# Softmax attention of a two-layer kernel: fp32r score products, columns taken first, lambda and silu moved

## The chip, the cores and the metric

One core of one Trainium2 chip runs the whole program. The metric is the device time of one execution in microseconds, as the median of three runs.

## What is computed

The program computes two transformer layers on 512 tokens of width 1024. The part around the change is the first half of layer one: a projection of the normed rows (with 16 meta tokens ahead of them), a gated linear attention, a differential softmax attention, and the output projection.

```python
dq, dk, dv, gq, gk, gv, gr, zf, zb = jnp.split(xn @ w_in, splits, axis=-1)
lam = exp(sum(lq1 * lk1)) - exp(sum(lq2 * lk2)) + lam_init
# 4 heads, each with two parts (c) of 64 dimensions; 512 + 16 keys
s = jnp.einsum('bqhcd,bkhcd->bhcqk', q, k)
p = jax.nn.softmax(s, axis=-1)
a = p[:, :, 0] - lam * p[:, :, 1]
da = rmsnorm(jnp.einsum('bhqk,bkhv->bqhv', a, v), subln_w) * (1.0 - lam_init)
go = rmsnorm(gla(...), gla_norm_w) * jax.nn.silu(gr)
h = h + jnp.concatenate([da, go], axis=-1) @ w_out
```

The expert layer (PEER) and the second layer follow; the change leaves their lines alone.

## The kernel before, in words

All order is written out by hand: each phase is a block with one program per engine, semaphores join the engines, and a block ends when every engine has ended its program. The 8 PSUM banks are `bank[:, b, :]`, 512 fp32 columns each. A large product is made as three fp32r products (hi x hi, lo x hi, hi x lo; `split_products`, L208 to L212). ScalarE rounds a value to `hi` and the difference `lo` is made on VectorE (for activations) or GpSimd (for weight slabs: L192 `round_hi`, L198 `take_lo`). Weights come through a ring of four slabs, loaded by SyncE (L186) as soon as GpSimd frees a raw slab.

**`phase_project_1`** (from L491) makes eight column blocks of the projection in the order zT, gq, gk, gv, q, k, v, gr, with the linear attention worked in between. VectorE takes gr out of the banks (`take(gr_b)`, L927), between the outputs 0 to 3 and 4 to 7 of the linear attention (`take_output`, L922).

**`phase_diff_attention`** (from L932) has three stretches.
The first makes ready: ScalarE squares `mix_g` (L981), takes silu of `gr` (L984), a square root (L986) and the exp for lambda (L988); VectorE reduces the squares (L1066), makes the sums of lambda from four rows that SyncE has just loaded (L976, L1070 to L1074), and only then takes the columns of q and k out of the banks (L1087, L1091, L1093). TensorE turns them by transposes (L1014, four banks in use, so those of k wait for the copies of q).
The second is a loop of 16 turns, one for a head and 128 queries. Its order on each engine, with r the turn:

- TensorE: scores of part 0 as soon as the exp of part 0 of turn r-1 is done, scores of part 1 as soon as that of part 1 is done (L1031 to L1038; each is one fp32 product of 512 keys, L1035, and one of 16 keys, L1037, and each of these leaves two MATMUL records); then the transposes of turn r-2 (L1043, L1045); then the output product of turn r-3 (L1055, L1057).
- VectorE: takes the output of turn r-4 (L1105); maximum of part 0 (L1113); reciprocals and the difference `a` of turn r-1 (L1127 to L1130); maximum of part 1; one unit of the linear attention's norm (`weigh_linear`, L1080, and for every fourth also L1083).
- ScalarE: copies of the transposes of turn r-3 (L995, L996); exp of part 0; exp of part 1 (L1003).

The third is the rounds 16 to 19 of the same loop, in which the last turns run out.

**`phase_mix_out`** (from L1170) turns `mix_g` and `mix` into columns (`TurnColumns`, L1139: transposes L1149, hi L1155, lo L1160) and multiplies by `w_out`. Before its first product stand, on ScalarE, the squares of `mix` (L1224), the hi of four column tiles, the root (L1229) and then the rounding of the weight slabs.

Of the kernel before, what the change touches and what calls it, by code (L numbers as in the profile page):

```python
# [490 lines left out]
def phase_project_1(nc, bank, const, io, life):  # L491


    with ExitStack() as ctx:
# [19 lines left out]
                 "k_taken", "a_done", "a_taken", "kv_done", "kv_taken", "states", "o_done", "o_taken")  # L514
        S = {n: s.sem(n) for n in names}
        ident = const[:, CONSTS["ident"][0]:CONSTS["ident"][1]]
# [52 lines left out]
        def _(sp):  # L569
# [14 lines left out]
            for b in blocks[2:]:  # L584
                gemm.on_sync(sp, b)
# [8 lines left out]
        def _(act):  # L594
# [67 lines left out]
            round_to(gr_b["slab0"] + SLOTS - 1)  # L662

# [144 lines left out]
        def _(dve):  # L808
# [118 lines left out]
            take(gr_b)  # L927
            for u in range(4, 8):
                take_output(u)


def phase_diff_attention(nc, bank, const, io, life):  # L932


    with ExitStack() as ctx:
        s = Scope(nc, ctx, "da")
        q, k, km, v, vm, mix, mix_g, gr = (life[n] for n in ("q", "k", "k_m", "v", "v_m", "mix", "mix_g", "gr"))
        qT = s.sb("qT", [P, DA_HEADS, T])
        kT = s.sb("kT", [P, DA_HEADS, TM])
        norm_w, sq = s.sb("norm_w", [P, GLA_DV]), s.sb("sq", [P, NT * GLA_HEADS, GLA_DV])  # L940
# [6 lines left out]
        lam_in = s.sb("lam_in", [P, 4, DA_DIM])  # L947
        lam_prod = s.sb("lam_prod", [P, 2, DA_DIM])
        lam_sum, lam = s.sb("lam_sum", [P, 2]), s.sb("lam", [P, 2])
        in_landed = s.sem("in_landed")  # L950
        cols_ready, w_landed = s.sem("cols_ready"), s.sem("norm_w_landed")
        squared, mean, rooted, gated = s.sem("squared"), s.sem("mean"), s.sem("rooted"), s.sem("gated")
        tp, lam_exp, lam_done = s.sem("transposed"), s.sem("lam_exp"), s.sem("lam_done")
# [16 lines left out]
        O_BANK, M_BANK, W_BANK = 4, 5, 6  # L970
        block = s.block()

        @block.sync
        def _(sp):
            for n, name in enumerate(("da_lambda_q1", "da_lambda_k1", "da_lambda_q2", "da_lambda_k2")):
                sp.dma_start(lam_in[:, n, :], io[name].to_broadcast([P, DA_DIM])).then_inc(in_landed, 16)  # L976
            sp.dma_start(norm_w[:, :], io["gla_norm_w"].to_broadcast([P, GLA_DV])).then_inc(w_landed, 16)

        @block.scalar
        def _(act):  # L980
            act.activation(sq[:, :, :].rearrange("p (t h) v -> p t h v", t=NT),  # L981
                           mix_g[:, :, :].rearrange("p t (h v) -> p t h v", h=GLA_HEADS), ACT.Square)\
                .then_inc(squared, 1)
            act.activation(gr[:, :, :], gr[:, :, :], ACT.Silu).then_inc(gated, 1)  # L984
            act.wait_ge(mean, 1)
            act.activation(root[:, :], ss[:, :], ACT.Sqrt).then_inc(rooted, 1)  # L986
            act.wait_ge(lam_done, 1)
            act.activation(lam[:, :], lam_sum[:, :], ACT.Exp).then_inc(lam_exp, 1)  # L988
# [19 lines left out]
        def _(pe):  # L1008
            def columns(n, src):

                if n >= 4:
                    pe.wait_ge(cols_ready, n - 3)
                for t in range(NT):
                    last = pe.transpose(bank[:, n % 4, t * P:(t + 1) * P], src(t), ident)  # L1014
                last.then_inc(tp, 1)

            for hd in range(DA_HEADS):
                columns(hd, lambda t: q[:, t, hd * P:(hd + 1) * P])
            for hd in range(DA_HEADS):
                columns(DA_HEADS + hd, lambda t: k[:, t, hd * P:(hd + 1) * P])  # L1020
            for hd in range(DA_HEADS):
                last = pe.transpose(bank[:, 4, hd * META:(hd + 1) * META], km[:, hd * P:(hd + 1) * P],
                                    ident[0:META, 0:META])
            last.then_inc(tp, 1)
            pe.wait_ge(cols_ready, 2 * DA_HEADS + 1)
            for r in range(len(turns) + 3):
                if r < len(turns):
                    hd, t = turns[r]
                    for c in range(2):
                        u = 2 * r + c  # L1030
                        if r:  # L1031
                            pe.wait_ge(exped, u - 1)
                        cc = slice(c * DA_DIM, (c + 1) * DA_DIM)
                        b = pair(r, c)
                        pe.matmul(bank[:, b, :], qT[cc, hd, t * P:(t + 1) * P], kT[cc, hd, 0:BANK],  # L1035
                                  start=True, stop=True)
                        pe.matmul(bank[:, b + 1, 0:TM - BANK], qT[cc, hd, t * P:(t + 1) * P],  # L1037
                                  kT[cc, hd, BANK:TM], start=True, stop=True).then_inc(scored, 1)  # L1038
# [23 lines left out]
        def _(dve):  # L1062
            chain = Chain(dve, vec)

            dve.wait_ge(squared, 1)
            chain(dve.tensor_reduce(ss[:, :], sq[:, :, :], AX.X, ALU.add))  # L1066
            dve.tensor_scalar(ss[:, :], ss[:, :], 1.0 / GLA_DV, EPS, ALU.mult, ALU.add).then_inc(mean, 1)
            dve.wait_ge(in_landed, 16 * 4)
            for n in range(2):
                chain(dve.tensor_tensor(lam_prod[:, n, :], lam_in[:, 2 * n, :], lam_in[:, 2 * n + 1, :], ALU.mult))  # L1070
            dve.tensor_reduce(lam_sum[:, :], lam_prod[:, :, :], AX.X, ALU.add).then_inc(lam_done, 1)
            dve.wait_ge(lam_exp, 1)
            chain(dve.tensor_tensor(lam[:, 0:1], lam[:, 1:2], lam[:, 0:1], ALU.subtract))
            chain(dve.tensor_scalar(lam[:, 0:1], lam[:, 0:1], -LAM_INIT, None, ALU.add))  # L1074
# [10 lines left out]
            for hd in range(DA_HEADS):  # L1085
                dve.wait_ge(tp, hd + 1)
                dve.tensor_scalar(qT[:, hd, :], bank[:, hd % 4, :], DA_DIM ** -0.5, None, ALU.mult)\  # L1087
                    .then_inc(cols_ready, 1)
            for hd in range(DA_HEADS):
                dve.wait_ge(tp, DA_HEADS + hd + 1)  # L1090
                dve.tensor_copy(kT[:, hd, META:TM], bank[:, hd % 4, :]).then_inc(cols_ready, 1)  # L1091
            dve.wait_ge(tp, 2 * DA_HEADS + 1)
            dve.tensor_copy(kT[:, :, 0:META],  # L1093
                            bank[:, 4, 0:DA_HEADS * META].rearrange("p (h m) -> p h m", m=META))\
                .then_inc(cols_ready, 1)

            dve.wait_ge(w_landed, 16)
            dve.wait_ge(rooted, 1)
            dve.wait_ge(gated, 1)
            chain(dve.reciprocal(root[:, :], root[:, :]))  # L1100
# [15 lines left out]
            for r in range(len(turns) + 4):  # L1116
# [15 lines left out]
                if r < len(turns):  # L1132
                    maximum(r, 1)
                    weigh_linear(r)
# [4 lines left out]
class TurnColumns:  # L1139
# [6 lines left out]
    def on_tensor(self, pe, ks):  # L1146
        for k in ks:
            for t in range(NT):
                last = pe.transpose(self.bank[:, k, t * P:(t + 1) * P], self.source(k, t), self.ident)  # L1149
# [1706 lines left out]
```

## Time and profile before

| | us |
|---|---|
| runs shown | 2702.55, 2706.24, 2708.90; median 2706.24 |
| the profiled execution: its own time | 2705.44 |
| its span, first to last instruction | 2703.3 |
| TensorE busy | 2614.3 (97%) |
| VectorE, ScalarE, GpSimd busy | 1552.1, 924.3, 1010.2 |

A start in the trace is in microseconds from the first instruction. A MATMUL record's length holds the way through the array, so the distance between two starts, not the length, is the pace. PEclk is the share of 2.4 GHz that was granted. A "<-" in brackets names what ended an engine's idle time. DVE is VectorE, ACT ScalarE, POOL GpSimd, PE TensorE, PEld its weight loads, SP SyncE.

### The profile page before, as it was taken

The page shows a single profiled execution, that of the slowest core. Times are in us where ns is not written, and L with a number is a line of the kernel's source. Part 1 is how long each engine was busy: PE and PEld are TensorE (multiplying, and loading weights), DVE is VectorE, ACT ScalarE, POOL GpSimd, SP SyncE. Part 2 cuts the span into 40 slices and gives each one's busy share as a digit, 9 for nine tenths or more (in the row PEclk, how much of TensorE's full clock was granted, in tenths as well). Part 3 has the DMA queues.
Part 4 walks back from the last instruction along what each step waited for, and adds up shares of the span by engine and source line. Part 5 has one row for each costly group of instructions (what it writes and reads, how often), then busy time and mean ns, then how long its engine had stood idle before and what let it go on. Part 6 is the DMA issues. An engine that isn't in the chain of part 4 may idle for free.

```text
span 2703.3 us, 33587 instructions
## 1 busy us (share of the span) xinstructions
PE 2614.3 (97%) x12573; PEld 2126.9 (79%) x12573; DVE 1552.1 (57%) x3298; ACT 924.3 (34%) x1434; POOL 1010.2 (37%) x615
## 2 busy tenths in 40 slices
PE   8998889999999999999999999999999999999997
PEld 7776678888888888888888888877977777788886
DVE  4234736999688522226888888844984445433322
ACT  4222523333344322223333333443234532322222
POOL 4220020389888888505777777110240000000000
PEclk9997999999999999999999999999999999999999
DMA  4200136845656766658999999832332123233331
GB/s 155 71 25 4 57 108 214 247 121 140 148 129 191 192 146 147 142 172 315 361 354 365 355 360 359 274 98 75 82 86 55 40 79 132 78 96 99 96 99 63
DMA packets 330944, 427.85 MB, mean 158 GB/s; under 512 B 58720, under 2 KB 246912, under 8 KB 330272
## 3 DMA queue, kind: packets, MB, share of 16 engines
q1 hardware_dynamic: 271392, 358.39, 41.2%
q0 software_dynamic: 59392, 67.34, 10.2%
q8 instruction: 100, 1.64, 0.2%
q14 instruction: 60, 0.49, 0.1%
HBM read 362.59 MB, written 63.05 MB: 157 GB/s over the span
## 4 chain that ended last, share of the span: by engine, by line
PE 80%; DVE 3%; ACT 2%; issue 1%; ACTq 0%; DVEq 0%
PE bank L208 25%; PE bank L211 25%; PE bank L212 25%; DVE s_wl L2476 1%; PE bank L1642 1%; PE bank L2414 1%; PE bank L1625 1%; PE bank L2389 0%; PE bank L2372 0%; PE bank L2412 0%; ACT s_wh L2158 0%; PE bank L460 0%; DVE s_score L2527 0%; DVE s_best L2523 0%; ACT L2174 0%
## 5 line engine op out<-in xcount | busy, mean ns | idle before, releaser
L1681 DVE TENSOR_TENSOR pe_wl<-pe_raw,pe_wh 128x1024 fp32r<-128x1024 f32 x272 | 353.8, 1303 | 381.7 <-ACT pe_wh L1541 365.9
L1471 POOL DMA_INDIRECT scratch_sums<-pe_pick,pe_cell_u x256 | 430.3, 1681 | 78.1 <-issue 77.8
L208 PE MATMUL bank<-pe_xh,pe_wh 128*128 128x512 f32 x1152 | 453.2, 393 | 1.4 <-DVE pe_xl L437 1.3
L212 PE MATMUL bank<-pe_xh,pe_wl 128*128 128x512 f32 x1152 | 448.6, 389 | 0.0
L211 PE MATMUL bank<-pe_xl,pe_wh 128*128 128x512 f32 x1152 | 448.5, 389 | 0.0
L1541 ACT ACTIVATE pe_wh<-pe_raw 128x1024 fp32r<-128x1024 f32 x272 | 288.0, 1059 | 323.9 <-PE bank L212 290.9
L2476 DVE TENSOR_TENSOR s_wl<-s_raw,s_wh 128x1024 fp32r<-128x1024 f32 x143 | 193.1, 1351 | 285.0 <-ACT s_wh L2158 283.6
L208 PE MATMUL bank<-pe_wh,pe_hh 128*128 128x512 f32 x768 | 303.7, 396 | 0.0
L211 PE MATMUL bank<-pe_wl,pe_hh 128*128 128x512 f32 x768 | 303.7, 396 | 0.0
L212 PE MATMUL bank<-pe_wh,pe_hl 128*128 128x512 f32 x768 | 303.7, 395 | 0.0
L208 PEld LDWEIGHTS bank<-pe_xh,pe_wh 128*128 128x128 f32 x1152 | 216.4, 188 | 46.2 <-issue 1.2
L212 PEld LDWEIGHTS bank<-pe_xh,pe_wl 128*128 128x128 f32 x1152 | 216.2, 188 | 45.6
L211 PEld LDWEIGHTS bank<-pe_xl,pe_wh 128*128 128x128 f32 x1152 | 216.5, 188 | 43.0
L1553 ACT ACTIVATE pe_a_out<-bank 128x512 f32<-128x512 f32 x128 | 76.5, 598 | 478.0 <-PE bank L212 430.9
L1513 POOL DMA_INDIRECT pe_a_own<-scratch_hidden,pe_cell_u x128 | 180.6, 1411 | 140.3 <-DMA scratch_hidden<-pe_a_out 100.6
L2158 ACT ACTIVATE s_wh<-s_raw 128x1024 fp32r<-128x1024 f32 x143 | 149.9, 1049 | 164.2 <-PE bank L212 164.2
L208 PE MATMUL bank<-s_xh,s_wh 128*128 128x512 f32 (+2 forms) x536 | 192.8, 360 | 7.4 <-DVE s_wl L2476 4.5
L1504 POOL DMA_INDIRECT pe_v_rows<-in_peer_v,pe_row_u x128 | 157.0, 1226 | 110.1 <-DVE b1r_h L1810 89.5
L211 PE MATMUL bank<-s_xl,s_wh 128*128 128x512 f32 (+2 forms) x536 | 187.8, 350 | 0.0
L212 PE MATMUL bank<-s_xh,s_wl 128*128 128x512 f32 (+2 forms) x536 | 187.2, 349 | 0.0
L208 PEld LDWEIGHTS bank<-pe_wh,pe_hh 128*128 128x128 f32 x768 | 144.4, 188 | 34.8
L211 PEld LDWEIGHTS bank<-pe_wl,pe_hh 128*128 128x128 f32 x768 | 144.4, 188 | 34.8
(449 smaller groups left out, 4656.8 us busy)
## 6 DMA issues: line engine op xcount, KB each, us to landing
pe_raw<-in_peer_u SPq DMA_DIRECT2D x128, 512.0 KB
pe_raw<-in_peer_v SPq DMA_DIRECT2D x128, 512.0 KB
scratch_hidden<-pe_a_out SPq DMA_DIRECT2D x128, 256.0 KB
pe_a_in<-scratch_hidden SPq DMA_DIRECT2D x128, 192.0 KB
s_raw<-in_w_in SPq DMA_DIRECT2D x48, 512.0 KB, 3.8
s_raw<-in_w_gate_up SPq DMA_DIRECT2D x44, 512.0 KB, 4.0
scratch_sums<-pp_zeros SPq DMA_DIRECT2D x16, 1024.0 KB, 6.3
pe_added_gate<-scratch_sums SPq DMA_DIRECT2D x32, 512.0 KB
```

The lines of the kernel that those rows point to most:

```text
L208: first = pe.matmul(out, lhs[0], rhs[0], start=start, stop=False, skip_group_check=skip)
L211: pe.matmul(out, lhs[0], rhs[1], start=False, stop=False, skip_group_check=skip)
L212: return pe.matmul(out, lhs[1], rhs[0], start=False, stop=stop, skip_group_check=skip)
L1471: pool.indirect_dma_start(cells, bass.IndirectOffsetOnAxis(ap=cell_u[:, t, at:at + 1], axis=0), pick[:, t, 2, at:at + 1], None, compute_op ...
L1504: pool.indirect_dma_start(v_rows[:, r % ROW_SLOTS, :], None, io["peer_v"].rearrange("n j d -> (n j) d"), bass.IndirectOffsetOnAxis(ap=row_ ...
L1513: pool.indirect_dma_start(a_own[:, r:r + 1], None, hidden.rearrange("n j (t one) -> (n j t) one", one=1), bass.IndirectOffsetOnAxis(ap=cel ...
L1541: act.activation(wh[:, i % RING, :], raw[:, i % RAW, :], ACT.Copy).then_inc(S["w_hi"], 1)
L1553: act.activation(a_out[:, n % 4, :], bank[:, A_BANK + i % 2, :], ACT.Gelu).then_inc(S["taken"], 1)
L1625: last = pe.matmul(bank[:, S_BANK + n % 2, t * P:(t + 1) * P], qT[:, n % 2, t * P:(t + 1) * P], keys[:, n, :], start=True, stop=True)
L1681: dve.tensor_tensor(wl[:, i % RING, :], raw[:, i % RAW, :], wh[:, i % RING, :].bitcast(F32), ALU.subtract).then_inc(S["w_lo"], 1)
L2158: act.activation(wh[:, i % RING, 0:width(i)], raw[:, i % RAW, 0:width(i)], ACT.Copy)\
L2476: dve.tensor_tensor(wl[:, i % RING, 0:width(i)], raw[:, i % RAW, 0:width(i)], wh[:, i % RING, 0:width(i)].bitcast(F32), ALU.subtract).then ...
```

## The change

Scores are made of three fp32r products instead of one fp32 product, alternating between the two parts, which lie on array rows 0 to 63 and 64 to 127. So q and k are kept as hi and lo, taken from eight banks first of all in the phase. Lambda, silu and the load of the norm's weights move into the projections. The norm's sums of the linear attention move behind the maxima of turn 0, its root into turn 1, and its 16 units from rounds 0 to 15 to rounds 4 to 19. In the output projection the columns come ahead of the squares, the first slab is rounded ahead of the root, and the products wait for each column tile by itself. The diff, cut:

```diff
 phase_project_1, sync:
-            for b in blocks[2:]:
+            for b in blocks[2:4]:
+                gemm.on_sync(sp, b)
+            sp.wait_ge(S["z_done"], NT + 1)
+            for n, name in enumerate(("da_lambda_q1", "da_lambda_k1", "da_lambda_q2", "da_lambda_k2")):
+                sp.dma_start(lam_in[:, n, :], io[name].to_broadcast([P, DA_DIM])).then_inc(S["lam_landed"], 16)
+            sp.dma_start(L["norm_w"][:, :], io["gla_norm_w"].to_broadcast([P, GLA_DV])).then_inc(S["norm_w_landed"], 16)
+            for b in blocks[4:]:
                 gemm.on_sync(sp, b)
 phase_project_1, scalar, at its end:
+            act.wait_ge(gemm.bank_free, gemm.freed(gr_b))
+            act.activation(L["gr"][:, :, :], L["gr"][:, :, :], ACT.Silu)
+            act.wait_ge(S["lam_done"], 1)
+            act.activation(lam[:, :], lam_sum[:, :], ACT.Exp).then_inc(S["lam_exp"], 1)
 phase_project_1, vector:
             take(gr_b)
+            ...
+            for n in range(2):
+                chain(dve.tensor_tensor(lam_prod[:, n, :], lam_in[:, 2 * n, :], lam_in[:, 2 * n + 1, :], ALU.mult))
+            dve.tensor_reduce(lam_sum[:, :], lam_prod[:, :, :], AX.X, ALU.add).then_inc(S["lam_done"], 1)
             for u in range(4, 8):
                 take_output(u)
+            dve.wait_ge(S["lam_exp"], 1)
+            chain(dve.tensor_tensor(lam[:, 0:1], lam[:, 1:2], lam[:, 0:1], ALU.subtract))
+            chain(dve.tensor_scalar(lam[:, 0:1], lam[:, 0:1], -LAM_INIT, None, ALU.add))
 phase_diff_attention, scalar:
+            for hd in range(DA_HEADS):
+                act.wait_ge(q_turned, hd + 1)
+                act.activation(qh[:, hd, :], bank[:, hd, :], ACT.Copy, scale=DA_DIM ** -0.5).then_inc(q_hi, 1)
+                act.wait_ge(k_turned, hd + 1)
+                act.activation(kh[:, hd, META:TM], bank[:, DA_HEADS + hd, :], ACT.Copy).then_inc(k_hi, 1)
 ...
+                if r == 1:
+                    act.wait_ge(mean, 1)
+                    act.activation(root[:, :], ss[:, :], ACT.Sqrt).then_inc(rooted, 1)
 phase_diff_attention, tensor:
             for hd in range(DA_HEADS):
+                columns(hd, hd, q, q_turned)
+                columns(DA_HEADS + hd, hd, k, k_turned)
             ...
                     hd, t = turns[r]
-                    for c in range(2):
-                        u = 2 * r + c
-                        if r:
-                            pe.wait_ge(exped, u - 1)
-                        ...
+                    if r:
+                        pe.wait_ge(exped, 2 * r)
+                    tokens = slice(t * P, (t + 1) * P)
+                    for keys, over in ((slice(0, BANK), 0), (slice(BANK, TM), 1)):
+                        for n, (x, y) in enumerate(((qh, kh), (qh, kl), (ql, kh))):
+                            for c in range(2):
+                                cc = slice(c * DA_DIM, (c + 1) * DA_DIM)
+                                last = pe.matmul(bank[:, pair(r, c) + over, 0:keys.stop - keys.start],
+                                                 x[cc, hd, tokens], y[cc, hd, keys], start=n == 0, stop=n == 2)
+                                if over and n == 2:
+                                    last.then_inc(scored, 1)
 phase_diff_attention, vector:
+            for hd in range(DA_HEADS):
+                dve.wait_ge(q_hi, hd + 1)
+                dve.scalar_tensor_tensor(ql[:, hd, :], bank[:, hd, :], DA_DIM ** -0.5, qh[:, hd, :].bitcast(F32),
+                                         ALU.mult, ALU.subtract).then_inc(columns_ready, 1)
+                ...
                 if r < len(turns):
                     maximum(r, 1)
-                    weigh_linear(r)
+                if r == 0:
+                    norm_sums()
+                if r == LINEAR_FROM:
+                    dve.wait_ge(rooted, 1)
+                    chain(dve.reciprocal(root[:, :], root[:, :]))
+                if LINEAR_FROM <= r:
+                    weigh_linear(r - LINEAR_FROM)
 phase_mix_out, scalar:
+            turn.on_scalar(act, first)
             act.activation(sq[...], mix[...], ACT.Square).then_inc(squared, 1)
-            turn.on_scalar(act, first)
+            gemm.on_scalar(act, blocks[0], 0, slice(0, 1))
             act.wait_ge(mean, 1)
             act.activation(root[:, :], ss[:, :], ACT.Sqrt).then_inc(rooted, 1)
-            gemm.on_scalar(act, blocks[0], 0, AHEAD)
+            gemm.on_scalar(act, blocks[0], 0, slice(1, SLOTS - 1))
 phase_mix_out, tensor:
-            pe.wait_ge(turn.done, HALF_K)
+            def turned(kt):
+                if kt < HALF_K:
+                    pe.wait_ge(turn.done, kt + 1)
```

Lambda's tiles and the norm's weights lie in the space of `zT`, which nothing reads after the gates' first product; `LINEAR_FROM` is 4.

## Rows read from the trace of the kernel before

**Rows 1.** The page: busy time by engine (share of the span)

```profile
PE 2614.3 (97%) x12573; PEld 2126.9 (79%) x12573; DVE 1552.1 (57%) x3298; ACT 924.3 (34%) x1434; POOL 1010.2 (37%) x615
```

**Rows 2.** Busy time by stretch: make ready, loop at half clock, loop at full clock

```profile
core 0: us, PE busy (x) PEld busy (x) DVE busy (x) ACT busy (x) POOL busy (x), PEclk, DMA share, GB/s
233.36:247.07 13.71, 5.62 (x37) 5.16 (x37) 8.59 (x17) 8.11 (x7) 0.00 (x0) 0.75 0.06 14
...
258.20:269.40 11.20, 11.20 (x42) 8.34 (x42) 6.03 (x15) 3.83 (x11) 0.00 (x0) 0.50 0.01 1
269.50:313.79 44.29, 44.29 (x246) 31.23 (x246) 35.74 (x89) 23.64 (x66) 0.00 (x0) 1.00 0.00 1
```

**Rows 3.** Timeline, end of the projections to the first scores (start, us, engine)

```profile
226.66 0.42 DVE L922 COPY b1l_mix_g<-bank 128x256 f32<-128x256 f32 x1 [1.15 <-PE bank L796]
...
233.38 1.93 ACT L981 ACTIVATE da_sq<-b1l_mix_g 128x2048 f32<-128x2048 f32 x1 [36.01 <-PEq L494]
233.40 1.94 PE L1014 MATMUL bank<-b1c_const,b1p_q 128*128 128x128 f32 x16 [0.80 <-PEq L494]
...
241.99 2.48 DVE L1087 TENSOR_SCALAR da_qT<-bank 128x512 f32<-128x512 f32 x4
...
247.07 1.14 PE L1035 MATMUL bank<-da_kT,da_qT 64*128 64x512 f32 x4 [0.65 <-DVE da_kT L1093]
```

**Rows 4.** Timeline, one turn of the loop at full clock, and its last

```profile
305.50 0.71 DVE L1113 TENSOR_REDUCE da_nmax<-bank 128x1 f32<-128x528 f32 x1 [0.60 <-PE bank L1037]
...
307.60 0.70 DVE L1113 TENSOR_REDUCE da_nmax<-bank 128x1 f32<-128x528 f32 x1
...
308.33 0.70 ACT L1003 ACTIVATE da_p<-bank,da_nmax 128x528 f32<-128x528 f32 x1 [1.30 <-DVE da_nmax L1113]
...
309.17 0.18 PEld L1035 LDWEIGHTS bank<-da_kT,da_qT 64*128 64x128 f32 x1 [0.24 <-ACT da_p L1003]
...
313.79 0.71 DVE L1113 TENSOR_REDUCE da_nmax<-bank 128x1 f32<-128x528 f32 x1 [0.60 <-PE bank L1037]
```

**Rows 5.** Timeline: scores at half clock, one part alone, then two parts together

```profile
253.95 2.07 PE L1035 MATMUL bank<-da_kT,da_qT 64*128 64x512 f32 x2 [0.94 <-ACT da_p L1003]
...
256.30 0.71 DVE L1113 TENSOR_REDUCE da_nmax<-bank 128x1 f32<-128x528 f32 x1 [0.88 <-PE bank L1037]
...
266.11 1.23 PE L1035 MATMUL bank<-da_kT,da_qT 64*128 64x512 f32 x2
```

**Rows 6.** Timeline of TensorE, full clock: two passes of one score product; fp32r products' pace

```profile
304.21 0.69 PE L1035 MATMUL bank<-da_kT,da_qT 64*128 64x512 f32 x1
...
304.74 0.59 PE L1035 MATMUL bank<-da_kT,da_qT 64*128 64x512 f32 x1
...
222.06 0.40 PE L211 MATMUL bank<-p_w_lo,p_xh 128*128 128x512 f32 x1
...
222.29 0.39 PE L212 MATMUL bank<-p_w_hi,p_xl 128*128 128x512 f32 x1
```

**Rows 7.** Timeline of TensorE: transposes and output product, full clock, then half clock

```profile
310.36 0.28 PE L1043 MATMUL bank<-b1c_const,da_a 128*16 128x128 f32 x1
...
312.50 0.69 PE L1035 MATMUL bank<-da_kT,da_qT 64*128 64x512 f32 x1
...
262.22 0.38 PE L1043 MATMUL bank<-b1c_const,da_a 128*16 128x128 f32 x1
```

**Rows 8.** phase_mix_out: columns, the first slab (issue and landing), its first product

```profile
326.92 2.04 ACT L1155 ACTIVATE mo_xh<-bank 128x512 fp32r<-128x512 f32 x4
327.53 2.48 DVE L1160 TENSOR_TENSOR mo_xl<-bank,mo_xh 128x512 fp32r<-128x512 f32 x4 [2.73 <-ACT mo_xh L1155]
...
mo_w_raw<-in_w_out SPq DMA_DIRECT2D x1, 512.0 KB, 6.4
...
332.57 3.03 ACT L192 ACTIVATE mo_w_hi<-mo_w_raw 128x1024 fp32r<-128x1024 f32 x3
...
336.25 0.76 PE L208 MATMUL bank<-mo_w_hi,mo_xh 128*128 128x512 f32 x1 [9.04 <-issue]
```

More of the change, by code:

```diff
@@ L970, in phase_diff_attention @@
         O_BANK, M_BANK, W_BANK = 4, 5, 6
+        LINEAR_FROM = 4
         block = s.block()
[L973 to L977, printed above, removed]
         @block.scalar
         def _(act):
+            for hd in range(DA_HEADS):
[3 more added lines that the diff above has]
+                act.activation(kh[:, hd, META:TM], bank[:, DA_HEADS + hd, :], ACT.Copy).then_inc(k_hi, 1)
             act.activation(sq[:, :, :].rearrange("p (t h) v -> p t h v", t=NT),
@@ L983, in _ @@
                 .then_inc(squared, 1)
[L984 to L988, printed above, removed]
             for r in range(len(turns) + 3):
@@ L1008, in _, with columns @@
         def _(pe):
-            def columns(n, src):
-                if n >= 4:
-                    pe.wait_ge(cols_ready, n - 3)
+            def columns(b, hd, src, turned):
                 for t in range(NT):
-                    last = pe.transpose(bank[:, n % 4, t * P:(t + 1) * P], src(t), ident)
-                last.then_inc(tp, 1)
+                    last = pe.transpose(bank[:, b, t * P:(t + 1) * P], src[:, t, hd * P:(hd + 1) * P], ident)
+                last.then_inc(turned, 1)
             for hd in range(DA_HEADS):
-                columns(hd, lambda t: q[:, t, hd * P:(hd + 1) * P])
+                columns(hd, hd, q, q_turned)
+                columns(DA_HEADS + hd, hd, k, k_turned)
+            pe.wait_ge(columns_ready, 1)
             for hd in range(DA_HEADS):
-                columns(DA_HEADS + hd, lambda t: k[:, t, hd * P:(hd + 1) * P])
-            for hd in range(DA_HEADS):
-                last = pe.transpose(bank[:, 4, hd * META:(hd + 1) * META], km[:, hd * P:(hd + 1) * P],
+                last = pe.transpose(bank[:, 0, hd * META:(hd + 1) * META], km[:, hd * P:(hd + 1) * P],
                                     ident[0:META, 0:META])
-            last.then_inc(tp, 1)
-            pe.wait_ge(cols_ready, 2 * DA_HEADS + 1)
+            last.then_inc(k_turned, 1)
+            pe.wait_ge(columns_ready, 2 * DA_HEADS + 1)
             for r in range(len(turns) + 3):
@@ L1063, in _, with norm_sums @@
             chain = Chain(dve, vec)
[L1065 to L1074, printed above, removed]
+            for hd in range(DA_HEADS):
+                dve.wait_ge(q_hi, hd + 1)
+                dve.scalar_tensor_tensor(ql[:, hd, :], bank[:, hd, :], DA_DIM ** -0.5, qh[:, hd, :].bitcast(F32),
+                                         ALU.mult, ALU.subtract).then_inc(columns_ready, 1)
+                dve.wait_ge(k_hi, hd + 1)
+                dve.tensor_tensor(kl[:, hd, META:TM], bank[:, DA_HEADS + hd, :], kh[:, hd, META:TM].bitcast(F32),
+                                  ALU.subtract).then_inc(columns_ready, 1)
+            dve.wait_ge(k_turned, DA_HEADS + 1)
+            got = bank[:, 0, 0:DA_HEADS * META].rearrange("p (h m) -> p h m", m=META)
+            chain(dve.tensor_copy(kh[:, :, 0:META], got))
+            dve.tensor_tensor(kl[:, :, 0:META], got, kh[:, :, 0:META].bitcast(F32), ALU.subtract)\
+                .then_inc(columns_ready, 1)
+            def norm_sums():
+                dve.wait_ge(squared, 1)
+                chain(dve.tensor_reduce(ss[:, :], sq[:, :, :], AX.X, ALU.add))
+                dve.tensor_scalar(ss[:, :], ss[:, :], 1.0 / GLA_DV, EPS, ALU.mult, ALU.add).then_inc(mean, 1)
             def weigh_linear(r):
@@ L1083, in weigh_linear @@
                     dve.tensor_tensor(mix_g[:, t, :], mix_g[:, t, :], gr[:, t, :], ALU.mult)
[L1085 to L1100, printed above, removed]
             def take_output(e):
@@ L1148, in on_tensor @@
             for t in range(NT):
-                last = pe.transpose(self.bank[:, k, t * P:(t + 1) * P], self.source(k, t), self.ident)
+                last = pe.transpose(self.bank[:, 4 + k % 4, t * P:(t + 1) * P], self.source(k, t), self.ident)
             last.then_inc(self.turned, 1)
@@ L1245, in turn_rest @@
                     pe.wait_ge(turn.done, KD)
-            gemm.on_tensor(pe, blocks[0], between=turn_rest)
+            gemm.on_tensor(pe, blocks[0], between=turn_rest, ready=turned)
             gemm.on_tensor(pe, blocks[1])
@@ L2775, in block_1 @@
     life["gqk"], life["zT"] = s.sb("gqk", [P, 4, TM]), s.sb("zT", [P, 1, TM])
+    spare = life["zT"][:, 0, :]
+    life["lam_in"] = spare[:, 0:4 * DA_DIM].rearrange("p (n d) -> p n d", n=4)
+    life["lam_prod"] = spare[:, 4 * DA_DIM:6 * DA_DIM].rearrange("p (n d) -> p n d", n=2)
+    life["norm_w"] = spare[:, 6 * DA_DIM:6 * DA_DIM + GLA_DV]
+    life["lam_sum"], life["lam"] = (spare[:, BANK + 2 * n:BANK + 2 * n + 2] for n in range(2))
     phase_project_1(nc, bank, const, io, life)
```

32 lines of the change are left out of this document (13 added, 19 removed).

## The prediction

> **What bounds the kernel now.** I read the page first: TensorE is busy 97% of the span [rows 1], and every phase is closed by a block end, so time won or lost in one phase reaches the end nearly whole. Then I cut the changed stretch with a table of busy time by stretch [rows 2]. Making ready takes 13.71 us (233.36 to 247.07) with TensorE busy 5.62: nothing is bound there but a chain of small steps. In the loop TensorE is busy all the time, first at the half clock (258.20 to 269.40, granted 0.50), then at the full one (269.50 to 313.79, granted 1.00). From the first score (247.07, [rows 3]) to the last turn's first maximum (313.79, [rows 4]) the loop lasts 66.72 us. Last I read the timeline of single turns, to see what a turn is made of on each engine [rows 4 to 7].
>
> **Making ready.** Before, VectorE takes the first columns of q only at 241.99, behind the squares' sums and lambda, and the first score starts at 247.07 [rows 3]. After, the work is: four transposes at 1.94 / 16 = 0.12 each until head 0 of q is turned, with the tail of a record 0.75; its hi on ScalarE, 0.5 (2.04 for four, [rows 8]); then VectorE is the slower of the two with 0.62 per lo (2.48 for four, [rows 8]): eight are 4.96; two short ones for the meta columns and the wait of TensorE, 0.65. The first score is out 6.9 us after the phase's start: 13.7 - 6.9 = **-6.8 us**.
>
> What is moved into the projections: silu, its table load and lambda's exp on ScalarE, which stood idle there for 36.01 us; the sums of lambda on VectorE, four short steps, which idles 1.15 us ahead of output 4 [rows 3]; and five small loads that SyncE issues ahead of the slabs of q, with the ring four slabs ahead. These I cost at nothing. Without that cover they would be worth at most what they took in the phase, between the squares' end at 235.31 and 241.99: 6.7 us. Two small lambda steps behind the last output do lie on the path: **+0.3 us**.
>
> **The loop.** This is the large term, and it is not TensorE's work but the new wait. Scores of both parts of turn r now wait for both exps of turn r-1, and both are ready only near the end of the twelve products. On VectorE the order stays: maximum 0, `a` of the last turn, maximum 1. So each turn becomes one closed round: scores, maximum 0, `a`, maximum 1, exp 1, scores. Its legs from rows: maximum 0 to maximum 1, 307.60 - 305.50 = 2.10; maximum 1 to exp 1, 0.73; exp 1 to the start of the score product that waits for it, 309.17 - 308.33 = 0.84 [rows 4]. Together 3.67 us, at either clock, since no TensorE work is in it. Before, scores of part 0 ran under this chain. Now add the leg scores to maximum 0. Queued behind the waiting scores are the transposes and the output product of earlier turns, but these end in time at full clock: 312.50 - 310.36 = 2.14 us [rows 7].
>
> The leg's length: one fp32 product of one part takes 305.50 - 304.21 = 1.29 us at full clock [rows 4, 6], of which two passes of 0.43. The new leg has three passes of 0.23 (222.29 - 222.06, [rows 6]) if the two parts run together, and two more small products at the pace of a weight load, 0.11: 1.29 - 0.86 + 0.69 + 0.22 = 1.35. That the parts do run together, on different rows, I take from the half clock: two passes of one part alone last 2.07 us, two passes of both parts together 1.23 [rows 5]. The bound from above, one after the other: three passes and three small products more, 1.35 + 1.03 = 2.4. The bound from below: all small products hidden, 1.0. I take 1.35. At half clock: 256.30 - 253.95 = 2.35 [rows 5], less two passes (1.7), plus three (1.4), plus 0.45: 2.4 to 2.5.
>
> A turn is then 3.67 + 1.35 = 5.0 us at full clock and 3.67 + 2.4 = 6.1 at half clock; there TensorE's own work, 2.2 + (266.11 - 262.22) = 6.1 [rows 5, 7], is as long. From first score to last first maximum: the leg, a first turn without `a` (3.6, with 0.2 for the norm's sums, which otherwise hide behind exp and scores), and 14 turns. Full clock: 1.35 + 3.75 + 70.3 = 75.4, +8.7 us against 66.72. Half clock: 2.4 + 4.6 + 85 = 92, **+25**.
>
> Which clock? Before, TensorE is busy without a gap at full clock and keeps it; at the same full busy share it stayed at half for 11 us before [rows 2], so being busy is not enough to rise. After, at full clock it rests 5.0 - 3.5 = 1.5 us in each turn (1.35 + 2.14 of work), and at half clock hardly at all. So I expect it to fall and rise in turn, half the time each: **+17 us**. TensorE: Matmul & The Clock Gate in the Trainium skill (Why this matters for your kernels) advises only against idle stretches longer than any here, by which the clock would stay full and the loop's term would be +8.7; the trace gives it little support, as it shows the half clock with TensorE busy 11.20 of 11.20 us [rows 2].
>
> The same page (Part 3, The mechanism) says a weight load overlaps a product in flight only on other rows. By that each of three passes would pay its 0.11 load, 0.2 us a turn more and 3 us in all. The trace speaks against it: the second pass of one score product, on the same rows, has a record of 0.59 against the first one's 0.69 [rows 6], its load hidden. The sum goes by the row.
>
> **Run-out.** The last unit of the linear norm and a 128x512 product now come behind the last output on VectorE, where before all of it was done in the loop; these are of the size of the 0.62 lo and half of it: **+1.0 us**.
>
> **phase_mix_out.** Columns first and slab 0 rounded ahead of the root: ScalarE would be free at about 330, but slab 0, issued at 325.44, lands 6.4 us later, at 331.8 [rows 8]. From the start of its rounding to the first product are 336.25 - 332.57 = 3.7 us [rows 8]. So the first product moves from 336.25 to 335.5: **-0.7 us**. The root comes some 1.7 us later, and with it the weighing of `mix`; the first two slabs' products on TensorE hide that.
>
> **Sum.** -6.8 + 0.3 + 17 + 1.0 - 0.7 = +10.8 us. Against the profiled execution's 2705.44 that is 2716; the median of the runs is 0.8 above it, so 2717.
>
> **Rivals.**
> *Full clock throughout*: +8.7 in place of 17, sum +2.5, 2708.7. For it: 44 us of the loop before at full clock with mixed small products [rows 2]. Against: the rests in each turn. Chance 0.20.
> *Half clock throughout*: +25 and 2 more in the run-out, 2727. For it: 11.2 us at half clock at the loop's start before, with TensorE fully busy [rows 2]. Against: both parts together load all rows of the array, as at 266.11, just before it rose. Chance 0.12.
> *The parts don't run together* (the change doesn't do what it says): 14 turns longer by 1.03, on top of the full clock's sum, since TensorE then hardly rests: 2724; at half clock TensorE alone would need over 8 us a turn, some 2750. Against: [rows 5]. Chance 0.10.
> *Faster*: the closed round doesn't form, because the legs overlap more than the starts show, and a turn goes at VectorE's own work (it is busy 35.74 of 44.29 us there, [rows 2], 3.3 us a turn, with its waits 3.9). Then the loop takes 1.35 + 3.75 + 14 x 3.9 = 59.7, -7 us, and the sum is -13: 2693. It decides at a turn of 4.8 us: below, the kernel gains. Against: the order of VectorE's program and the wait for both exps leave no work to overlap. Chance 0.08.
>
> **The numbers.** The likeliest, clock in between, has 0.50; it gives 2717, in itself 2711 to 2723. The range 2704 to 2730 takes in the full clock and most of the half clock, and leaves out the faster case, the 2750 and a little at both ends. A measurement here tells 0.2%, some 5.4 us, from no change. Slower by more than that: 0.46 + 0.12 + 0.10 + 0.01; within: 0.04 of the likeliest, 0.18 of the full clock, 0.02 elsewhere; faster: 0.07. Together 0.69, 0.24, 0.07.
>
> **What would show it.** First score 6.9 us after the phase's start instead of 13.7; a turn of 5.0 to 6.1 us between first maxima, VectorE idle ahead of maximum 0 until the small products; two score passes of different parts starting together; granted clock changing inside the loop; `phase_mix_out`'s first product 0.7 us nearer to its start. The forecast is wrong if turns are under 4.8 us, if a lone pass is followed by the other part's, or if the projections end later by more than 0.5 us.

## The result, and the profile after

The changed kernel takes 2714.02 us, the kernel before 2706.24 (medians of six runs each): +7.8 us, a ratio of 1.0032 with a 95% interval of 1.0022 to 1.0042. It is slower, as forecast, by 7.8 us where 10.8 were expected. The profiled execution has a span of 2711.6 us, 8.3 above the one before.

First the page of the changed kernel, which answers to [rows 1]:

```profile
span 2711.6 us, 33725 instructions
...
PE 2614.2 (96%) x12637; PEld 2134.7 (79%) x12637; DVE 1551.8 (57%) x3299; ACT 929.6 (34%) x1443; POOL 1008.6 (37%) x615
```

TensorE's and VectorE's busy times are the same to a fraction of a microsecond, ScalarE's is 5.3 us longer and GpSimd's 1.6 us shorter; TensorE's share of the span fell. So what was lost is mostly waiting. Where, the table by stretch shows (it answers to [rows 2]): make ready, the loop in pieces of one clock level each, the run-out, `phase_mix_out`'s start.

```profile
core 0: us, PE busy (x) PEld busy (x) DVE busy (x) ACT busy (x) POOL busy (x), PEclk, DMA share, GB/s
233.87:240.54 6.67, 4.03 (x36) 3.79 (x36) 5.23 (x10) 5.81 (x9) 0.00 (x0) 1.00 0.01 1
240.54:262.20 21.66, 13.10 (x72) 10.60 (x74) 12.16 (x23) 10.27 (x23) 0.00 (x0) 0.54 0.01 1
262.80:283.20 20.40, 14.13 (x120) 11.51 (x118) 13.92 (x35) 8.85 (x24) 0.00 (x0) 1.00 0.00 1
283.30:300.20 16.90, 16.78 (x77) 13.44 (x77) 9.51 (x24) 6.63 (x18) 0.00 (x0) 0.50 0.00 0
300.40:310.40 10.00, 6.86 (x58) 5.58 (x57) 7.12 (x18) 4.42 (x12) 0.00 (x0) 1.00 0.01 2
310.60:322.07 11.47, 11.43 (x54) 9.18 (x53) 6.31 (x17) 4.42 (x12) 0.00 (x0) 0.50 0.00 1
322.07:334.82 12.75, 10.17 (x55) 8.12 (x54) 7.98 (x21) 3.70 (x10) 0.00 (x0) 0.77 0.00 1
```

The first score is out 6.67 us after the phase's start instead of 13.71. Then the clock goes half, full, half, full, half in the loop. At full clock TensorE is busy 14.13 of 20.40 us: it rests 31% of the time, where before it never did. In the two later stretches at half clock it is busy to the brim (16.78 of 16.90 us); in the first one it is busy 13.10 of 21.66 us.

One turn at full clock, from the timeline; it answers to [rows 4]:

```profile
304.20 0.50 PE L1048 MATMUL bank<-da_kh,da_qh 64*128 64x512 f32 x2 [1.57 <-ACT da_p L1017]
...
304.55 0.39 PE L1048 MATMUL bank<-da_kl,da_qh 64*128 64x512 f32 x2
304.78 0.39 PE L1048 MATMUL bank<-da_kh,da_ql 64*128 64x512 f32 x2
...
305.44 0.71 DVE L1118 TENSOR_REDUCE da_nmax<-bank 128x1 f32<-128x528 f32 x1 [0.92 <-PE bank L1048]
...
307.54 0.70 DVE L1118 TENSOR_REDUCE da_nmax<-bank 128x1 f32<-128x528 f32 x1
...
308.27 0.70 ACT L1017 ACTIVATE da_p<-bank,da_nmax 128x528 f32<-128x528 f32 x1 [1.30 <-DVE da_nmax L1118]
...
309.12 0.50 PE L1048 MATMUL bank<-da_kh,da_qh 64*128 64x512 f32 x2 [1.57 <-ACT da_p L1017]
```

This is the closed round. Each "x2" row is a pair, one product of each part, and the pair lasts 0.50 or 0.39, as one product does: the rows of the array work together, 0.23 us from pair to pair. From scores to maximum 0 it is 1.24 us; the rest, 3.68, holds no TensorE work, and TensorE waits 1.57 us for ScalarE. One turn: 4.91 us, against 3.86 and 4.43 in turn before. At half clock turns take 5.80 to 5.92.

In the table of waits (240 to 335 us) the same stands in two lines (columns: waiter, releaser, us in total, times, longest):

```profile
DVE da_nmax L1118 <- PE bank L1048: 26.4, 16, 3.0
...
PE bank L1048 <- ACT da_p L1017: 18.0, 9, 3.7
```

Before, these were 16.0 and 2.6 us.

The phase's end and the start of `phase_mix_out` (timeline; the last rows answer to [rows 8]):

```profile
333.29 0.29 DVE L1110 COPY b1m_mix<-bank 128x128 f32<-128x128 f32 x1 [1.47 <-PE bank L1070]
333.50 0.34 DVE L1101 SCALAR_TENSOR_TENSOR b1l_mix_g<-b1l_mix_g,da_root,b1p_zT 128x128 f32<-128x128 f32 x1
333.88 0.69 DVE L1104 TENSOR_TENSOR b1l_mix_g<-b1l_mix_g,b1g_gr 128x512 f32<-128x512 f32 x1
...
341.54 1.06 ACT L192 ACTIVATE mo_w_hi<-mo_w_raw 128x1024 fp32r<-128x1024 f32 x1 [0.78 <-DMA mo_w_raw<-in_w_out]
...
345.06 0.79 PE L208 MATMUL bank<-mo_w_hi,mo_xh 128*128 128x512 f32 x1 [6.74 <-POOL mo_w_lo L198]
```

The last unit of the norm and its 128x512 product stand behind the last output, and the rounding of slab 0 waits for its load.

The account in the two traces, as shifts of marks between the two profiled executions: phase start +0.5; first score -6.5 (247.07 to 240.54); last first maximum +8.3 (313.79 to 322.07), so the loop took 81.53 instead of 66.72; first transpose of `phase_mix_out` +9.75; first product there +8.8; the span's end +8.3.

### The profile page after: what moved, and what is told of

The parts are those of the page before. It is cut to its first block, busy times and chain, and to the rows that moved or that the text cites. A ratio compares the mean times of both kernels' runs of the same rounds, so it can differ in the third digit from the quotient of the medians.

```text
span 2711.6 us, 33725 instructions
## 1 busy us (share of the span) xinstructions
PE 2614.2 (96%) x12637; PEld 2134.7 (79%) x12637; DVE 1551.8 (57%) x3299; ACT 929.6 (34%) x1443; POOL 1008.6 (37%) x615
## 4 chain that ended last, share of the span: by engine, by line
PE 80%; DVE 3%; ACT 2%; issue 1%; ACTq 0%; DVEq 0%
PE bank L208 25%; PE bank L211 25%; PE bank L212 25%; DVE s_wl L2491 1%; PE bank L1657 1%; PE bank L2429 1%; PE bank L1640 1%; PE bank L2404 0%; PE bank L2387 0%; PE bank L2427 0%; ACT s_wh L2173 0%; PE bank L460 0%; DVE s_score L2542 0%; DVE s_best L2538 0%; ACT L2189 0%
```

## The experiments

All are edits of the changed kernel. "Loop" is from the first score to the last turn's first maximum; times of turns are those of one profiled execution. The kernel before was timed again beside each group of runs, at medians of 2704.14, 2704.60 and 2704.47 us, and the ratios are against these. So a difference in microseconds between runs of two groups, or against the 2706.24 of the result, is uncertain by some 2 us.

**Theory**: the joint wait together with VectorE's order closes the round, and the rests it makes let the clock fall. **Rivals**: the fp32r products themselves, the rest of the change, or the clock alone.

### Separate waits

```diff
-                    if r:
-                        pe.wait_ge(exped, 2 * r)
...
-                    for keys, over in ((slice(0, BANK), 0), (slice(BANK, TM), 1)):
-                        for n, (x, y) in enumerate(((qh, kh), (qh, kl), (ql, kh))):
-                            for c in range(2):
...
+                    for c in range(2):
+                        if r:
+                            pe.wait_ge(exped, 2 * r + c - 1)
+                        cc = slice(c * DA_DIM, (c + 1) * DA_DIM)
+                        for keys, over in ((slice(0, BANK), 0), (slice(BANK, TM), 1)):
+                            for n, (x, y) in enumerate(((qh, kh), (qh, kl), (ql, kh))):
...
+                        last.then_inc(scored, 1)
```

> The changed kernel, but each part's six fp32r products wait for that part's exp alone, as before the change, and stand one part after the other. If the joint wait for both exps is what costs, a turn falls from 4.91 us (full clock) to about 4.2: TensorE then has 2 x 1.15 us of scores, 0.64 and 1.5 us behind them, and little rest, so the clock stays full after the first turns. Loop from first score to last first maximum 66 to 69 us instead of 81.5, total 2699 to 2702. If the three fp32r products themselves or the rest of the change cost, the loop stays at 78 us or more and the total at 2711 or more.

2730.10 us (ratio 1.0097, 1.0084 to 1.0110): 16 us slower still. The forecast for the theory, 2699 to 2702, is missed by 28 us, and the rival's "2711 or more" came, but not for its reason. The loop takes 97.5 us, with every turn from the fifth on at 6.93. The table by stretch and the timeline of TensorE in this run:

```profile
270.00:300.00 30.00, 30.00 (x118) 25.11 (x118) 14.53 (x35) 10.27 (x28) 0.00 (x0) 0.50 0.00 1
```

```profile
300.21 0.79 PE L1048 MATMUL bank<-da_kh,da_qh 64*128 64x512 f32 x1
...
300.81 0.62 PE L1048 MATMUL bank<-da_kl,da_qh 64*128 64x512 f32 x1
...
301.24 0.62 PE L1048 MATMUL bank<-da_kh,da_ql 64*128 64x512 f32 x1
...
301.24 0.79 PE L1048 MATMUL bank<-da_kh,da_qh 64*128 64x512 f32 x2
```

TensorE is busy 30.00 of 30.00 us and the clock is half from 241.07 to the loop's end. The last row merges part 1's first product with a small one of part 0. The two parts overlap for one large product only, so scores hold the engine 3.05 us (300.21 to the next transposes at 303.26) and with 3.9 behind them the turn is 6.93. Two things changed at once, the wait and the pairing, and the clock on top. The next runs part them.

### Joint wait, no pairs

The changed kernel's wait, but part 0's six products ahead of part 1's six.

```diff
                     if r:
                         pe.wait_ge(exped, 2 * r)
...
-                    for keys, over in ((slice(0, BANK), 0), (slice(BANK, TM), 1)):
-                        for n, (x, y) in enumerate(((qh, kh), (qh, kl), (ql, kh))):
-                            for c in range(2):
...
+                    for c in range(2):
+                        cc = slice(c * DA_DIM, (c + 1) * DA_DIM)
+                        for keys, over in ((slice(0, BANK), 0), (slice(BANK, TM), 1)):
...
```

> The changed kernel with its joint wait and its twelve fp32r products, but part 0's six first and then part 1's six, instead of in pairs. If rows of the array overlap only where products of the two parts stand next to each other, scores at half clock take 3.0 us instead of 2.1, TensorE is then the bound at 3.0 + 3.9 = 6.9 us a turn as in the run with separate waits, and the half clock stays for the whole loop: loop 98 to 102 us, total 2730 to 2734. If the separate waits, not the lost pairing, made that run slow, this one stays near the changed kernel: a turn of 4.9 to 5.9, total 2712 to 2718.

2735.18 us (1.0111, 1.0097 to 1.0126), loop 100.5, 6.93 and 6.94 a turn, half clock to the end:

```profile
270.00:300.00 30.00, 30.00 (x118) 25.05 (x118) 14.18 (x35) 8.84 (x24) 0.00 (x0) 0.50 0.00 1
```

So the lost pairing, not the separate waits, made 6.93 us at the half clock. The pairs are worth 21 us here: about 1.1 us a turn (5.80 to 5.92 against 6.93) as long as the clock is half, and for the rest the full clock, to which the changed kernel rose and this one did not.

### Separate waits, clock lifted

```diff
                     last.then_inc(o_done, 1)
+                if r in (3, 4):
+                    for n in range(12):
+                        pe.matmul(bank[:, W_BANK + (r - 3) % 2, :], qh[:, 0, 0:P], kh[:, 0, 0:BANK], start=True, stop=True)
```

> The run with separate waits (6.93 us a turn, half clock throughout) with twelve products of 512 columns added on TensorE behind the output product of turns 3 and of turn 4 alone (they compute nothing of use and cost up to 5 us each at half clock). If that run was slow by the clock and not by its waits, the clock rises there and stays, since TensorE is then busy nearly without a rest: turns 6 to 15 take 4.1 to 4.4 us and the total falls from 2730 to 2709 to 2714. If its order is what makes 6.93 us, the turns stay there and the total is 2735 or more.

2706.86 us (1.0006, 0.9997 to 1.0016): 23 us less than without 24 products that compute nothing of use. The profiled execution was the fastest of ten (2701.35). In it turns 4 and 5 come 9.70 and 6.61 us after the one before, then the same program runs at 3.84 to 4.34:

```profile
270.00:300.00 30.00, 30.00 (x200) 25.13 (x199) 24.51 (x60) 15.46 (x42) 0.00 (x0) 1.00 0.00 1
```

Busy 30.00 of 30.00 us like the two runs before, but at 1.00. With separate waits either level holds itself up. At full clock separate waits, even unpaired, give 4.1 us a turn against the joint wait's 4.91: the wait costs 0.8 us a turn, as the theory says of the closed round; in the run with separate waits alone the clock had hidden that.

### The products of before

fp32 products as before, all else changed: once with each part's own wait (the wait lines of the first experiment), once with the joint wait. Both make part 0's products ahead of part 1's. The diff, cut to what both share:

```diff
-        qh, ql = s.sb("qh", [P, DA_HEADS, T], F32R), s.sb("ql", [P, DA_HEADS, T], F32R)
+        qh, ql = s.sb("qh", [P, DA_HEADS, T]), s.sb("ql", [P, DA_HEADS, T])
...
-                        for n, (x, y) in enumerate(((qh, kh), (qh, kl), (ql, kh))):
+                        for n, (x, y) in enumerate(((qh, kh),)):
```

> The changed kernel with the scores of before: one fp32 product per part, each after its own exp; q and k are kept unrounded and the lo parts are made but not used. All else of the change stays. The theory gives the first score at 6.6 us after the phase's start, a loop as before (66.7 us, or a little off by where the clock changes) and a run-out 1 to 1.5 us longer: total 2706.2 - 6.5 + 1.2 - 0.9 = 2700. If the rest of the change costs in the loop (the norm's units moved, roots in turn 1), the total is 2706 or more.

> The scores of before (one fp32 product per part) under the changed kernel's joint wait, the rest as changed; against the run with fp32 products and own waits (2698.4) this differs by the wait alone. The closed round gives exp 1 to scores 0.84, scores to maximum 0 1.29, maximum 0 to maximum 1 2.10, maximum 1 to exp 1 0.73: 4.96 us a turn at full clock (6.1 at half) in place of 4.1, a loop of 76 to 86 us, total 2708 to 2718. If the loss belongs to the fp32r products and not to the wait, the total stays at 2698 to 2701.

With own waits 2698.40 us (0.9978, 0.9969 to 0.9987), with the joint wait 2714.57 (1.0035, 1.0022 to 1.0048). The two programs differ by the wait alone, and it costs 16 us (15 by the ratios, as the two were timed in different groups). In the joint run a turn is 4.97 us at full clock (three turns of 6.03 and one of 6.15 fall at half clock), where own waits give 4.07 and 4.22; the loops are 79.8 and 67.45 us. One turn of the joint run:

```profile
299.25 1.26 PE L1048 MATMUL bank<-da_kh,da_qh 64*128 64x512 f32 x8 [1.56 <-ACT da_p L1017]
...
300.54 0.71 DVE L1117 TENSOR_REDUCE da_nmax<-bank 128x1 f32<-128x528 f32 x1 [1.71 <-PE bank L1048]
...
302.64 0.70 DVE L1117 TENSOR_REDUCE da_nmax<-bank 128x1 f32<-128x528 f32 x1
...
303.37 0.70 ACT L1017 ACTIVATE da_p<-bank,da_nmax 128x528 f32<-128x528 f32 x1 [1.30 <-DVE da_nmax L1117]
```

1.29, 2.10 and 0.73 once more, with 0.85 to the next score. (The "x8" row merges the records of both parts; in it their first passes start 0.01 us apart, so here the two parts run together though they stand one behind the other in the program.) The products are not the cause; under the joint wait fp32 (2714.57) and fp32r in pairs (2714.02) are alike. And the rest of the change, by itself, gains 6 to 8 us (2698.40 against 2704.14 beside it and 2706.24 in the result).

### The rest of TensorE filled

Four products of 512 columns at the end of TensorE's part of rounds 1 to 14, whose results nobody reads.

```diff
                     last.then_inc(o_done, 1)
+                if 1 <= r < len(turns) - 1:
+                    for n in range(4):
+                        pe.matmul(bank[:, W_BANK + (r - 3) % 2, :], qh[:, 0, 0:P], kh[:, 0, 0:BANK], start=True, stop=True)
```

> The changed kernel with four products of 512 columns added on TensorE behind each turn's output product (0.93 us at full clock, into a bank that nobody reads; it adds work and computes nothing of use). It fills part of TensorE's rest of 1.5 us. If the half clock costs what the trace says (seven or eight turns at 5.8 to 5.9 instead of 4.91), turns stay at 4.91 once the clock has risen, the loop takes 76 to 78 us instead of 81.5, and the total is 2709 to 2711. If the clock does not depend on the rest, the added work makes half-clock turns of 7.7 us, and the total is 2720 or more.

2710.65 us (1.0023, 1.0013 to 1.0032), 3.4 less than the changed kernel, with more work. The interval overlaps that of the changed kernel (1.0022 to 1.0042), so here the traces decide more than the times. Turns 5 to 15 all take 4.90 to 4.92, loop 77.6. The clock over that stretch:

```profile
266.00:300.00 34.00, 29.54 (x216) 22.89 (x215) 22.89 (x59) 15.46 (x42) 0.00 (x0) 1.00 0.00 1
```

So added work keeps the clock up, and the falls inside the loop cost some 4 to 5 us; the round of 4.91 stays. That it is the rests by themselves that let the clock fall is not shown. The filler takes away rest and adds dense products at once, and the fp32 run with the joint wait speaks against so simple a rule. It rests as much at full clock (1.56 us a turn, 69% busy like the changed kernel's 14.13 of 20.40), and yet its clock, once risen, fell in the loop but once, after 17.1 us, for 3.4 us, and then stayed full for 37.5 us:

```profile
287.00:320.40 33.40, 23.00 (x157) 16.44 (x156) 21.68 (x54) 14.84 (x42) 0.00 (x0) 1.00 0.00 1
```

The changed kernel's clock fell after 20.5 and after 10.2 us at full, for 17.1 us each time. These are one execution each.

### `a` ahead of maximum 0

```diff
-                if r < len(turns):
-                    maximum(r, 0)
                 if 1 <= r <= len(turns):
                     e = r - 1
...
                                              a[:, e % 2, :], ALU.mult, ALU.add).then_inc(diffed, 1)
                 if r < len(turns):
+                    maximum(r, 0)
                     maximum(r, 1)
```

> The changed kernel with one thing moved on VectorE: a of the last turn ahead of maximum 0, so that it runs while the scores do. If the closed round sets the turn, its legs become exp 1 with its end 1.0, a 1.48, both maxima 0.62 and 0.73: 3.8 us a turn instead of 4.9, a loop of 59 to 62 us and a total of 2691 to 2694. TensorE then rests about 0.4 us a turn and the clock stays full. The rival, that the half clock after each rest is the cause and the order is not, gives at most what the clock took: 74 us and 2706.

2692.23 us (0.9958, 0.9945 to 0.9972), loop 62.9: 20 to 22 us less than the changed kernel and 11 to 14 less than the one before (the lower figures by the ratios), by one moved step. The first turns still fall at half clock (4.38 to 5.91 us); then the clock stays full to the loop's end, and turns take 3.73, every fourth 3.90:

```profile
286.75 0.51 PE L1048 MATMUL bank<-da_kh,da_qh 64*128 64x512 f32 x2 [0.39 <-ACT da_p L1017]
286.93 0.49 DVE L1131 TENSOR_SCALAR da_a<-da_p,da_inv 128x528 f32<-128x528 f32 x1
...
288.22 1.31 DVE L1118 TENSOR_REDUCE da_nmax<-bank 128x1 f32<-128x528 f32 x2
...
290.48 0.50 PE L1048 MATMUL bank<-da_kh,da_qh 64*128 64x512 f32 x2 [0.39 <-ACT da_p L1017]
```

`a` now runs while the scores do, the two maxima follow on each other ("x2", 1.31), and TensorE's wait for ScalarE has fallen from 1.57 to 0.39. Of the 18.6 us by which the loop is shorter, 4.7 are the five turns that no longer fall at half clock late in it; the rest, 0.9 us a turn, is the shorter round.

### Three refinements

All three have `a` ahead of maximum 0. First, the 16 units of the linear norm in rounds 2 to 17:

```diff
-        LINEAR_FROM = 4
+        LINEAR_FROM = 2
...
-                if LINEAR_FROM <= r:
+                if LINEAR_FROM <= r < len(turns) + LINEAR_FROM:
```

> The run with a ahead of maximum 0 (2692.2) with the 16 units of the linear norm in rounds 2 to 17 instead of 4 to 19, so that none of them stands behind the last output. If the last unit and its 128x512 product cost the end of the run-out what the trace says, the phase ends 0.9 to 1.0 us earlier after the last output: total 2691 to 2692, which a measurement can hardly tell, but the trace can. The rival is that two more units in turns 2 and 3 lengthen those turns by as much.

2694.07 us (0.9958, 0.9947 to 0.9970): not to be told from the run before in time. In the trace the run-out is shorter, 0.76 us from the last output's copy to the next phase's first transpose instead of 1.72; the loop is 63.1 instead of 62.9, and that execution reached its first score 2.6 us later, in stages that no edit touched.

Then `a` cut in two, part 0 ahead of `take_output` and part 1 behind it:

```diff
+                if 1 <= r <= len(turns):
+                    dve.wait_ge(exped, 2 * e + 1)
+                    if e >= 2:
+                        dve.wait_ge(a_turned, e - 1)
+                    chain(dve.reciprocal(inv[:, o:o + 1], total[:, o:o + 1]))
+                    chain(dve.tensor_scalar(a[:, e % 2, :], p[:, e % 2, 0, :], inv[:, o:o + 1], None, ALU.mult))
                 if r >= 4:
                     take_output(r - 4)
                 if 1 <= r <= len(turns):
                     dve.wait_ge(exped, 2 * e + 2)
+                    chain(dve.reciprocal(inv[:, o + 1:o + 2], total[:, o + 1:o + 2]))
...
```

> The run with a ahead of maximum 0 (2692), with a further cut in two on VectorE: the reciprocal of part 0 and the first product need only exp 0 and are made while exp 1 runs, so that between exp 1 and maximum 0 only two short steps and the second product stand (1.1 us instead of 1.48). If that chain sets the turn of 3.73 us, the turn falls to 3.4 to 3.5, where TensorE's own 3.4 us stop it, and the total to 2687 to 2690. If TensorE or VectorE's whole work already sets it, nothing moves: 2691 to 2693.

2692.12 us (0.9955, 0.9941 to 0.9969): nothing gained. The chain did get shorter, three turns of four take 3.56, but the fourth takes 4.21 where it was 3.90, and the mean is 3.72 where it was 3.77. VectorE is now near its bound:

```profile
270.00:300.00 30.00, 26.93 (x218) 21.85 (x218) 28.81 (x75) 16.97 (x49) 0.00 (x0) 1.00 0.01 1
```

It is busy 28.81 of 30.00 us, against 27.12 in the same stretch of the run with `a` whole; the cut itself added instructions. That it sets the turn is read from this share, not tested.

The same with idle products at the loop's start, against the fall of the clock there:

```diff
+            pe.wait_ge(columns_ready, 2)
+            for n in range(8):
+                pe.matmul(bank[:, 4, :], qh[:, 0, 0:P], kh[:, 0, META:TM], start=True, stop=True)
             pe.wait_ge(columns_ready, 2 * DA_HEADS + 1)
...
                     last.then_inc(o_done, 1)
+                if r < 3:
+                    for n in range((7, 7, 4)[r]):
+                        pe.matmul(bank[:, W_BANK + (r + 1) % 2, :], qh[:, 0, 0:P], kh[:, 0, META:TM], start=True, stop=True)
```

> The same with products of 512 columns added on TensorE that compute nothing of use: eight while it waits for the last columns, and seven, seven and four behind the scores of turns 0, 1 and 2, where it has no transposes or outputs yet. If the half clock of the first turns costs what the traces say (turns 1 to 4 take 4.4 to 5.9 us instead of 3.7), the clock stays full from the start and the total is 3 to 6 us lower than without them. If the clock falls in spite of them, they cost 2 to 6 us.

2687.77 us (0.9939, 0.9925 to 0.9952), the fastest kernel of this study: 16.7 us below the kernel before as timed beside it (2704.47), some 25 below the changed one. The clock does not stay full, as was expected, but it falls 7.5 us later (249.41 instead of 241.93) and rises 6.2 us earlier (256.23 instead of 262.41). Turns 3 to 5 take 4.75, 3.57 and 3.77 in place of 4.39, 5.91 and 3.87. Turns 1 and 2 gain nothing: turn 1 takes 5.43 in both runs, here at full clock and there at half, because VectorE, which makes the sums of the norm there (2.28 us), sets it and not TensorE. From first maximum to last the profiled loop is 2.1 us shorter; the medians differ by 4.4.

## Why the prediction was right

*Sign and size.* 2717 was said and 2714 measured, and the likeliest case was the one that came: the clock in between. One sign of being wrong that it named, projections that end more than 0.5 us later, was just touched (0.51). By its steps:

| step | said | in the trace |
|---|---|---|
| first score after the phase's start | 6.9 | 6.67 |
| projections' end | +0.3 | +0.5 |
| scores to maximum 0, full clock | 1.35 | 1.24 |
| the other legs of the round | 3.67 | 3.68 |
| a turn, full and half clock | 5.0 and 6.1 | 4.91 and 5.80 to 5.92 |
| loop's term | +17 | +14.8 |
| run-out | +1.0 | +1.5 |
| first product of `phase_mix_out` | -0.7 | -0.9 |

*The loop.* The mechanism was named as it is: the joint wait and VectorE's order make each turn a closed round. The two runs with fp32 products show the wait (16 us), the one with `a` moved shows the order (20 to 22 us). The term was 2 us too large because the leg from scores to maximum 0 was. Two additional small products were to add 0.11 each; in the trace the second starts 0.03 behind the first and only the third 0.11 behind the second (1.24 against 1.35). At half clock the leg is 2.12, not 2.4: there a pass was put at 0.47 and takes 0.43, and the small products were too large again.

*The clock.* Half the turns at each level was a choice between two bounds that no row set. That eight of fifteen turns were slow (5.55 to 5.92 us) in the profiled run is therefore in part luck, and 7 of the 14.8 us of the loop's term hang on it (each of the eight was 0.6 to 1.0 us longer than 4.91). The reason given, that rests make it fall, is in part borne out: less rest kept it up in the filled run and in the one with `a` moved, but the fp32 run with the joint wait rested as much and hardly fell. By the advice of TensorE: Matmul & The Clock Gate in the Trainium skill (Why this matters for your kernels), taken alone, the loop should have kept the full clock; here it fell at 283.21 with no rest longer than 1.6 us in the turns before (TensorE busy 14.13 of 20.40 us), and the measurement decides.

*The rows together.* Pairs start together and last as long as one, 0.39 us. The sentence of the same page (Part 3, The mechanism) that a load overlaps products in flight only on other rows would by itself have made a pair's pace an estimated 0.34 (0.23 and a load's 0.11); the rows show 0.23, and the measurement decides.

*A miss of mine.* The expectation for separate waits was 2699 to 2702, and 2730 came. The step that failed was "little rest, so the clock stays full": the clock falls 1.6 us after the first score (241.07 against 239.51), and nothing in that program lifted it again. For the forecast of the change this was hidden, as with the pairs it did rise.

What stays open: what precisely lets the clock rise and fall. The runs show only that it rose over paired fp32r turns with TensorE busy 12.40 of 19.70 us (243.00 to 262.70 of the changed kernel), and did not over unpaired ones busy 75.00 of 75.00 (262 to 337 of the run with separate waits). At full clock with like rests it fell soon under paired fp32r products and hardly under fp32 products.

## What to carry to other kernels

When a wait is widened from one event to two, redraw the round it closes: add up every leg between that wait and the next, in the waiting engines' program order, and compare it with the period before. Here 6.5 us won ahead of the loop were lost twice over by such a round, and one step moved in VectorE's order won 20 to 22 us back. Look at the granted clock beside busy time: TensorE, 100% busy at half clock with unpaired products, was helped by 24 products more and not by less work.

## What the runs showed that was not expected

- One program with two speeds: separate waits run at 6.93 us a turn at half clock or at 3.84 to 4.34 at full clock, each busy 30.00 of 30.00 us, and 24 products of no use early on decide which. They made that kernel 23 us faster.
- TensorE started part 1's first product (301.24, on rows 64 to 127) together with part 0's third, and ahead of part 0's three small products, which stand earlier in the program.
- In `phase_mix_out` a step of 16 columns on VectorE that takes 0.17 us elsewhere took 1.93 while GpSimd made a slab's lo. In four other runs the same step started beside GpSimd's and took 1.46 to 1.55, and each time it ended within 0.03 us of GpSimd's end; where it came ahead of it, as in the run with the joint wait and no pairs, it took 0.17:

```profile
342.67 2.34 POOL L198 TENSOR_TENSOR mo_w_lo<-mo_w_raw,mo_w_hi 128x1024 fp32r<-128x1024 f32 x1 [141.06 <-ACT mo_w_hi L192]
343.11 1.93 DVE L1272 TENSOR_SCALAR mo_ss<-mo_ss 128x16 f32<-128x16 f32 x1
```
